# 16-bit lookups with one operand in PSUM, and the spreading of the routing weights four blocks sooner

### What is the reference?

```python
def _peer(h, w_q, keys1, keys2, u, v):          # h: (1, 512, 1024)
    q = (h @ w_q).reshape(b, n, 8, 256)
    s1 = jnp.einsum('bnhd,kd->bnhk', q[..., :128], keys1)    # 128 keys
    s2 = jnp.einsum('bnhd,kd->bnhk', q[..., 128:], keys2)
    v1, i1 = lax.top_k(s1, 16)
    v2, i2 = lax.top_k(s2, 16)
    cand = (v1[..., :, None] + v2[..., None, :]).reshape(b, n, 8, 256)
    top_v, top_i = lax.top_k(cand, 16)
    e1 = jnp.take_along_axis(i1, top_i // 16, axis=-1)       # the lookups
    e2 = jnp.take_along_axis(i2, top_i % 16, axis=-1)
    ids = e1 * 128 + e2                                      # of 16384 experts
    wts = jax.nn.softmax(top_v, axis=-1)
    ...
        ue = jnp.take(u, idx, axis=0)
        act = jnp.einsum('td,tkd->tk', hx, ue)
        coef = w * jax.nn.gelu(act, approximate=False)
        ve = jnp.take(v, idx, axis=0)
        return jnp.einsum('tk,tkd->td', coef, ve)
```

### What does the change do?

The lookups work on whole token blocks in 16 bits (two halves of the heads in 32 bits before): one operand of the comparison and of the product lies in PSUM, the other in SBUF, and the hits go to SBUF. The constants of the comparison are copied to PSUM once. The ids are formed with the second key copied to PSUM, and the sparse weights are written by the softmax's product instead of by a copy; both copies of the second key count as search steps. PART_A falls from 48 to 44, and with it EXP_AT from 43 to 39 and the transposes from block 46 to 42; the gathers are due from block 12 on instead of 13, in the same rhythm, and the last spreads begin at block 110 instead of 111.

```diff
@@ -94,11 +94,11 @@
...
 FEW_STEP = NU // TOK_STEP
-PART_A = 48
+PART_A = 44
 EXP_AT = PART_A - 5
...
 PART_END = PART_A + FEW_STEP // 7 * 8 + FEW_STEP % 7
-FEW_AT = 111
+FEW_AT = 110
@@ -133,7 +133,7 @@
...
 SEARCH_ROWS = ((0,) * 7, (0,) * 7, (2,) * 6 + (1,), (2,) * 6 + (1,))
-SEARCH_AT = ((17, 13), (30, 13))
+SEARCH_AT = ((15, 11), (27, 11))
 EARLY_ROWS = 2
@@ -231,7 +231,7 @@
...
     for k in range(U_ROWS):
-        due = 13 + 6 * k // 5 if k < FIRST_ROWS else max(first[-1], used[k] - 5)
+        due = 12 + 6 * k // 5 if k < FIRST_ROWS else max(first[-1], used[k] - 5)
         behind = row_behind(k)
@@ -342,7 +342,9 @@
...
...
         blk_raw = [at(f"blk_raw{i}", (rD, rD + 4 * K, rC, rC + 4 * K)[i], [D]) for i in range(U_RING)]
-        tif = at("tif", rB + 10 * K, [2, PH, TOPK])
+        key_of = at("key_of", rB + 10 * K, [2, PH, TOPK], F16)
+        place = at("place", rB + 11 * K, [2, PICKS, 2], F16)
+        hit = at("hit", rJ + 4 * K, [PICKS, TOPK], F16)
         g_buf = at("g_buf", rD + 8 * K, [G_BUFS, NU])
@@ -430,11 +432,11 @@
...
         iota_b = small("iota_b", [P], F16)
-        iota_k = small("iota_k", [TOPK])
+        iota_k = small("iota_k", [TOPK], F16)
...
         mask = small("mask", [HEADS, P])
-        row_start = small("row_start", [TOPK])
+        row_start = small("row_start", [TOPK], F16)
         low_bits = small("low_bits", [1], U32)
@@ -462,12 +464,16 @@
...
         few_wide = y_banks[:, 2, :]
-        eq = ps[:, 2:4, :].rearrange("p b n -> p (b n)").rearrange("p (h k a) -> p h k a", h=PH // 2, k=TOPK)
         cp_at = ps[:, 4, :].bitcast(U32).rearrange("p (r k) -> p r k", r=4)
         at_f32 = ps[:, 4, :].rearrange("p (r h k) -> p r h k", r=4, h=PH)
-        cpf = ps[:, 5, 0:2 * PICKS].rearrange("p (r k) -> p r k", r=2)
+        cpf = ps[:, 5, 0:PICKS]
+        second_key = ps[:, 4, 0:PICKS]
+        mark_words = ps[:, 5, PICKS:PICKS + TOPK].bitcast(U32)
+        marks = ps[:, 5, PICKS:PICKS + TOPK].bitcast(F16).rearrange("p (r i) -> p r i", r=2)
+        key_words = ps[:, 5, 0:PICKS].bitcast(U32)
+        keys_at = ps[:, 5, 0:PICKS].bitcast(F16).rearrange("p (r h i) -> p r h i", r=2, h=PH)
         ids_of = ps[:, 5, 2 * PICKS:4 * PICKS].rearrange("p (r h k) -> p r h k", r=2, h=PH)
-        sums_of = ps[:, 3, 0:TB * PH]
+        sums_of = ps[:, 5, 0:TB * PH]
...
@@ -589,8 +595,8 @@
...
         per_first = 5 * (1 + 2 * PH)
-        per_rest = 5 + 5 * (1 + PH) + 5 + 6 + 1 + 4 * 3 + 1
-        search_steps = PH * 5 * (1 + 2 * IN_QUERIES) + (TB - IN_QUERIES) * per_first + TB * per_rest
+        per_rest = 5 + 5 * (1 + PH) + 5 + 10 + 2 * 3
+        search_steps = PH * 5 * (1 + 2 * IN_QUERIES) + (TB - IN_QUERIES) * per_first + TB * per_rest + 4
@@ -1751,27 +1757,30 @@
...
                 top_of = at_f32[:, 1, :, 0]
-                step(dve.tensor_copy(cpf[:, 0, :], cp[:]), False)
-                step(dve.tensor_copy(cpf[:, 1, :], cp_at[:, 0, :]), False)
+                step(dve.tensor_copy(cpf, cp[:]), False)
+                step(dve.tensor_copy(place[:, 1, :, :], cp_at[:, 0, :].unsqueeze(2).broadcast_to([P, PICKS, 2])), False)
                 step(dve.tensor_copy(top_of, first[:, :, 0]), False)
                 step(dve.tensor_copy(ids_of, ti[k][:]))
-                step(dve.tensor_copy(tif[:, 1, :, :], ids_of[:, 1, :, :]), False)
-                step(dve.tensor_copy(tif[:, 0, :, 0:1], ids_of[:, 0, :, 0:1]), False)
-                step(dve.tensor_tensor(tif[:, 0, :, 1:TOPK], ids_of[:, 0, :, 1:TOPK], ti[k][:, 0, :, 0:TOPK - 1],
+                step(dve.tensor_copy(place[:, 0, :, :], cpf.unsqueeze(2).broadcast_to([P, PICKS, 2])), False)
+                step(dve.tensor_copy(key_of[:, 1, :, :], ids_of[:, 1, :, :]), False)
+                step(dve.tensor_copy(key_of[:, 0, :, 0:1], ids_of[:, 0, :, 0:1]), False)
+                step(dve.tensor_tensor(key_of[:, 0, :, 1:TOPK], ids_of[:, 0, :, 1:TOPK], ti[k][:, 0, :, 0:TOPK - 1],
                                        ALU.subtract), False)
...
                                        top_of.unsqueeze(2).broadcast_to([P, PH, TOPK]), ALU.subtract))
+                step(dve.tensor_scalar(key_words, key_of[:].rearrange("p r h i -> p (r h i)").bitcast(U32), 0, None,
+                                       ALU.bitwise_or))
                 for half in range(2):
-                    for g in range(2):
-                        heads, of = slice(g * PH // 2, (g + 1) * PH // 2), slice(g * PICKS // 2, (g + 1) * PICKS // 2)
-                        by_pick = eq.rearrange("p h k a -> p (h k) a")
-                        shape = [P, PICKS // 2, TOPK]
-                        step(dve.tensor_tensor(by_pick, cpf[:, half, of].unsqueeze(2).broadcast_to(shape),
-                                               (iota_k if half else row_start)[:].unsqueeze(1).broadcast_to(shape),
-                                               ALU.is_equal if half else ALU.is_ge))
-                        step(dve.tensor_tensor(eq, eq, tif[:, half, heads, :].unsqueeze(2).broadcast_to(
-                            [P, PH // 2, TOPK, TOPK]), ALU.mult))
-                        step(dve.tensor_reduce(picks[:, half, tb, of], by_pick, AX, ALU.add))
+
+                    by_two = hit[:].rearrange("p k (i two) -> p k i two", two=2)
+                    shape = [P, PICKS, TOPK // 2, 2]
+                    step(dve.tensor_tensor(by_two, place[:, half, :, :].unsqueeze(2).broadcast_to(shape),
+                                           marks[:, half, :].rearrange("p (i two) -> p i two", two=2).unsqueeze(1).broadcast_to(shape),
+                                           ALU.is_equal if half else ALU.is_ge))
+                    by_head = hit[:].rearrange("p (h k) i -> p h k i", h=PH)
+                    step(dve.tensor_tensor(by_head, by_head, keys_at[:, half, :, :].unsqueeze(2).broadcast_to(
+                        [P, PH, TOPK, TOPK]), ALU.mult))
+                    step(dve.tensor_reduce(picks[:, half, tb, :], hit[:], AX, ALU.add))
                     between()
...
@@ -1785,14 +1794,15 @@
...
+            for half, starts in enumerate((row_start, iota_k)):
+                words = mark_words[:, half * TOPK // 2:(half + 1) * TOPK // 2]
+                step(dve.tensor_scalar(words, starts[:].bitcast(U32), 0, None, ALU.bitwise_or), half)
             for i, tb in enumerate(TOP_ORDER):
                 search(tb, i, rows_between(SEARCH_ROWS[i]))
-                if tb == TD:
-                    dve.scalar_tensor_tensor(ids[:], picks[:, 0, tb, :], 128.0, picks[:, 1, tb, :], ALU.mult,
-                                             ALU.add).then_inc(ids_done, 1)
-                if tb == TD - 1:
-                    dve.scalar_tensor_tensor(few_ids[:], picks[:, 0, tb, :], 128.0, picks[:, 1, tb, :], ALU.mult,
-                                             ALU.add).then_inc(ids_done, 1)
+                if tb in (TD, TD - 1):
+                    step(dve.tensor_copy(second_key, picks[:, 1, tb, :]))
+                    dve.scalar_tensor_tensor((ids if tb == TD else few_ids)[:], picks[:, 0, tb, :], 128.0, second_key,
+                                             ALU.mult, ALU.add).then_inc(ids_done, 1)
             assert n[0] == search_steps, (n[0], search_steps)
@@ -1801,10 +1811,13 @@
...
             dve.wait_ge(soft_step, 2)
-            pw = picks[:, 2, :, :].rearrange("p b (h k) -> p (b h) k", h=PH)
-            dve.tensor_tensor(pw, pw, sums_of.unsqueeze(2).broadcast_to([P, TB * PH, TOPK]), ALU.mult).then_inc(soft_step, 1)
-            dve.wait_ge(soft_step, 3)
-            dve.tensor_copy(sp_w[:], picks[:, 2, TD, :]).then_inc(sp_w_done, 1)
+            pw = picks[:, 2, 0:TD, :].rearrange("p b (h k) -> p (b h) k", h=PH)
+            dve.tensor_tensor(pw, pw, sums_of[:, 0:TD * PH].unsqueeze(2).broadcast_to([P, TD * PH, TOPK]),
+                              ALU.mult).then_inc(soft_step, 1)
+            dve.tensor_tensor(sp_w[:].rearrange("p (h k) -> p h k", h=PH),
+                              picks[:, 2, TD, :].rearrange("p (h k) -> p h k", h=PH),
+                              sums_of[:, TD * PH:TB * PH].unsqueeze(2).broadcast_to([P, PH, TOPK]),
+                              ALU.mult).then_inc(sp_w_done, 1)
...
                 return row.unsqueeze(2).broadcast_to([P, ND, 2])
```

### What did one profiled run look like?

How to read it: one execution, slowest core, us unless ns; L and a number is a source line. 1 busy time by engine, 2 the same in 40 slices (tenths; PEclk the granted TensorE clock), 3 DMA queues, 4 the chain that set the end, 5 groups by cost and what they waited for, 6 DMA issues and landing times.

```text
span 1424.1 us, 22569 instructions
## 1 busy us (share of the span) xinstructions
PE 1396.8 (98%) x8225; PEld 1227.4 (86%) x8225; DVE 1204.0 (85%) x2671; ACT 586.9 (41%) x888; POOL 774.1 (54%) x541
## 2 busy tenths in 40 slices
PE   8999999999999999999999999999999999999998
PEld 4888877788899999999999999788888888888886
DVE  5787869767899979999996797888888888898987
ACT  4433144633434434555554443443433333333333
POOL 0230100014569996655657855487876776777760
PEclk9999999999999999999999999999999999999999
DMA  9872333225369998899999979999999999999993
GB/s 376 308 276 90 119 134 102 61 74 165 98 209 330 322 318 283 297 392 388 382 404 387 396 295 359 399 413 416 418 416 369 390 410 402 407 403 406 414 401 152
DMA packets 165061, 440.82 MB, mean 310 GB/s; under 512 B 14832, under 2 KB 63728, under 8 KB 164976
## 3 DMA queue, kind: packets, MB, share of 16 engines
q1 hardware_dynamic: 74048, 195.52, 37.2%
q0 software_dynamic: 51264, 186.67, 34.1%
q10 hardware_dynamic: 39664, 57.58, 10.8%
HBM read 398.40 MB, written 41.29 MB: 309 GB/s over the span
## 4 chain that ended last, share of the span: by engine, by line
PE 74%; DVE 10%; DMA 8%; ACT 3%; POOL 2%; issue 2%; SPq 1%; another core or an unknown queue 0%; ACTq 0%; DVEq 0%; POOLq 0%
PE ps L1979 23%; PE ps L1980 23%; PE ps L1981 23%; DMA blk_raw<-u_t 5%; DVE rows L1730 2%; PE ps L2386 1%; DMA rows<-u_nat,ids 1%; DVE ws_lo L1891 1%; DMA ada_w<-w_ada 1%; ACT ws_hi L1116 1%; PE ps L2325 1%; DMA rows<-u_nat,few_row_ids 1%; POOL rows L788 1%; PE ps L1996 1%; DVE one_plain L1855 0%
## 5 line engine op out<-in xcount | busy, mean ns | idle before, releaser
L1979 PE MATMUL ps<-vs_hi,coef_hi 128*128 128x512 f32 x768 | 299.0, 389 | 2.0 <-DVE coef_lo L1936 2.0
L1980 PE MATMUL ps<-vs_lo,coef_hi 128*128 128x512 f32 x768 | 298.8, 389 | 0.0
L1981 PE MATMUL ps<-vs_hi,coef_lo 128*128 128x512 f32 x768 | 298.8, 389 | 0.0
L1979 PE MATMUL ps<-hT_hi,ws_hi 128*128 128x320 f32 (+1 forms) x832 | 275.0, 331 | 3.6 <-DVE ws_lo L1891 2.3
L1981 PE MATMUL ps<-hT_hi,ws_lo 128*128 128x320 f32 (+1 forms) x832 | 269.9, 324 | 0.0
L1980 PE MATMUL ps<-hT_lo,ws_hi 128*128 128x320 f32 (+1 forms) x832 | 269.9, 324 | 0.0
L1730 DVE CUSTOM_DVE_ANT_0 rows<-rows,ps 128x1024 f32<-128x1024 f32 x192 | 226.4, 1215 | 26.5 <-DMA rows<-u_nat,ids 15.3
L823 POOL TENSOR_TENSOR vs_lo<-blk_raw,vs_hi 128x1024 fp32r<-128x1024 f32 x60 | 144.8, 2413 | 84.1 <-DVE coef_lo L1936 83.8
L788 POOL DMA_INDIRECT rows<-u_nat,ids x128 | 144.4, 1128 | 56.4 <-DVE sp_act L1730 26.7
L1170 ACT ACTIVATE vs_hi<-blk_raw 128x1024 fp32r<-128x1024 f32 x128 | 135.0, 1055 | 92.5 <-PE ps L1981 83.1
L1979 PEld LDWEIGHTS ps<-vs_hi,coef_hi 128*128 128x128 f32 x768 | 144.1, 188 | 32.8 <-DVE coef_lo L1936 2.8
(11 more groups left out here) (359 smaller groups left out, 2695.3 us busy)
## 6 DMA issues: line engine op xcount, KB each, us to landing
blk_raw<-u_t SPq DMA_DIRECT2D x128, 512.0 KB
blk_raw<-v_nat SPq DMA_DIRECT2D x128, 512.0 KB
g_dram<-g_buf ACTq DMA_DIRECT2D x124, 160.0 KB
grp_g<-g_dram ACTq DMA_DIRECT2D x31, 640.0 KB
w_dram<-w_stage SPq DMA_DIRECT2D x32, 512.0 KB
grp_w<-w_dram ACTq DMA_DIRECT2D x31, 512.0 KB
part_w<-w_ada POOLq DMA_DIRECT2D x24, 512.0 KB, 6.0
raw<-w_in SPq DMA_DIRECT2D x20, 512.0 KB, 6.2
```

The lines of the kernel that those rows point to most:

```text
L1979: pe.matmul(o, lh, rh, start=start, stop=False, skip_group_check=True)
L1980: pe.matmul(o, lh, rl, start=False, stop=False, skip_group_check=True)
L1981: return pe.matmul(o, ll, rh, start=False, stop=stop, skip_group_check=True)
```

### How fast was the old version?

| | |
|---|---|
| time, median of 3 runs | 1423.77 us (1423.36 to 1425.74) |
| span of the profiled execution | 1424.1 us |
| busy in the span: TensorE, VectorE, GpSimd, ScalarE | 98%, 85%, 54%, 41% |
| TensorE idle from 395 to 520 us (blocks of u, no spreading) | 0.0 us |
| TensorE idle from 520 to 545.5 us | 2.3 us |
| TensorE idle from 545.5 to 900 us (spreading, to the first blocks of v) | 6.9 us |
| TensorE idle from 1000 to 1400 us (blocks of v) | 0.0 us |
| granted clock of TensorE in each of these stretches | 1.00 of full speed |

### What did the forecast say?

The prediction took TensorE to set the time, waiting for the softmax ahead of the transposes. From 1423.8 us, 16.7 lost and 3 won back gave 1437.5 us, range 1430 to 1443, slower with a chance of 0.90.

### Did it help?

The kernel now needs 1.0% more time.

| | before | after |
|---|---|---|
| median of 6 runs each, beside each other | 1426.12 us (1423.36 to 1432.68) | 1439.66 us (1438.25 to 1447.24) |
| ratio | 1 | 1.0101, 95% interval 1.0077 to 1.0124 |
| span of the profiled execution | 1424.1 us | 1437.9 us |
| VectorE busy in the span | 1204.0 us | 1183.5 us |
| TensorE idle ahead of the transposes | 2.4 us | 19.0 us |

The account below looks back on a forecast made before the run.

Parts of the forecast that it names:

- The main cause: Ahead of the transposes, TensorE waits 19.1 us for the softmax instead of 2.4: 16.7 us lost.
- The link through ScalarE's list: Row 27's gather follows block 44, whose rounding stands behind the exponential: 15.9 us from the exponential's start to the transposes.
- The first link: Ahead of the softmax, the exponential also waits for row 25, due behind block 42's rest: about 530.4 earliest, estimate 532.5.
- Won back: Of TensorE's 6.9 us of idle time behind the transposes, 3 us are won back.
- way to the other side: Ahead of the transposes, row 27 lands in time, the wait vanishes, later waits shrink 2 us: 1419.5 us; faster had 0.06.

### Why was the prediction right, and which of its steps were off?

It said 1437.5 us, slower with a chance of 0.90; the changed kernel took 1439.66 us, within the range, and the wait of TensorE ahead of the transposes, which it put at 19.1 us, measured 18.96. Against the runs of the kernel before the rise was forecast as 13.7 us and measured as 13.5 (1426.12 to 1439.66). The terms one by one:

**The main cause.** The transposes wait for the softmax. TensorE multiplies at the same pace before and after, so having them four blocks of u sooner pays only if the softmax comes 14.1 us sooner. It came 2.95 us later (the transposes start at 548.55 instead of 545.60), because the gathered rows that VectorE reduces ahead of the softmax follow the blocks that GpSimd works off (2.4 us of rest and 1.1 us of gather for each, at 3.52 us a block), and were moved by one block while the transposes were moved by four, and because the last of these rows now stood behind the exponential in ScalarE's order, which cost 10 of the 19 us. TensorE stood for 19.0 us instead of 2.4. This is shown from three sides: with the new lookups in the old schedule the wait vanishes and the kernel takes 0.9954 of the time before; with the old lookups in the new schedule the wait is 24.4 us and the ratio 1.0125; with nothing but the exponential moved behind one more rounding in ScalarE's list, the wait is 8.9 us and the ratio 1.0045.

**The link through ScalarE's list: right.** ScalarE takes the softmax's exponential and the rounding of the blocks of u in one order. Row 27, the last gathered row ahead of the softmax, is issued behind the rest of block 44, whose rounding stands behind the exponential. From the exponential's start to the transposes the prediction put 15.9 us; it took 13.8 (534.76 to 548.55). The next rounding came 1.6 us after the exponential's start instead of 3.0, as the ids that ScalarE sends off in between were ready by then, and the gather took 5.7 us instead of 6.45 with its issue. Taking this link away won 10 us of the wait.

**The first link: named wrongly.** The prediction let the arrival of row 25, two rows before the last, hold the exponential back, to 530.4 at the earliest (the terms that it gives add up to 529.95), and put the exponential at 532.5. VectorE never waited for row 25; only its reduction and the copy of the second key stand ahead of the exponential, with 1.5 us. It waited for row 22, five rows before the last, whose gather took 7.24 us (508.80 to 516.06), and behind it came the conversions, both lookups and rows 23 to 25, so the exponential began at 534.76. This error of 2.3 us and the 2.1 us of the link behind it cancelled; that the wait came out within 0.2 us is luck to that extent.

**The clock: missing in the sum.** Behind the wait TensorE's granted clock was 0.50, its lower level of 1.2 GHz (549 to 553 us), against 1.00 in all stretches of before. Its nine transposes took 2.18 us instead of 1.20, and the first matmuls behind them followed each other at 0.27 us instead of 0.15. From the first transpose to the first spreading matmul it took 14.15 us (548.55 to 562.70) where it took 11.61 before (545.60 to 557.21): 2.5 us lost.

**Won back: undersized.** The prediction gave 3 us of TensorE's later idle time back; from 560 to 915 us it idled for 1.7 us instead of 6.9 from 545.5 to 900, so 5.2. The sum of the two traces is 16.6 + 2.5 - 5.2 = 13.9 us, and the spans differ by 13.8. So here too two errors, 2.5 and 2.2 us, nearly cancelled in the forecast. What shortened the later waits stays open. It does not come with the schedule as such: from the first spreading matmul on, over the same work, the idle time was 1.7 us in the changed kernel and 6.8 before, but 4.1 with the exponential one block later and 5.9 with the old lookups in the new schedule.

**The lookups.** The prediction's way to the other side was that the wait vanishes and the freed VectorE takes 2 us off the later waits, for 1419.5 us (1419.4 by its terms). With the old schedule the new lookups do about this: the wait is gone and the later idle time is 4.2 us instead of 6.8. But they do not make the rows come sooner. From 400 to 640 us VectorE waited for gathered rows for 7.7 us before, for 22.9 with the new lookups in the old schedule and for 28.0 in the changed kernel: most of the 19 to 20 us that the lookups freed on VectorE turned into waiting under either schedule.

### What carries over to other kernels?

Ahead of moving a stage sooner, list everything its first instruction waits for, and look for what each of these is tied to: here rows of a gather were tied to the block count, and GpSimd, with 2.4 us of rest and 1.1 us of gather in the 3.52 us of a block, issued these rows at most one for each block, so work saved on VectorE did not move them. An engine that runs its list in order turns one blocking wait into a delay of everything behind it; moving the exponential behind the next rounding took 10 us off a wait of 19. Judge such a change by the wait that it is meant to remove, and price a new wait of TensorE with the slow matmuls behind it (1.4 to 2.7 us here).

### What did the runs show of the hardware?

A wait of 2.4 us of TensorE left its granted clock at 1.00; waits of 8.9, 19.0 and 24.4 us (the last with the old lookups in the new schedule) were each followed by the lower level, a granted clock of 0.50: the nine transposes took 2.18 us in all three, against 1.20 us, and 320 columns 0.27 us, against 0.15. From the first transpose to the first spreading matmul the time lost was 2.7 us behind the wait of 8.9 (538.27 to 552.60), 2.5 behind that of 19.0 and 1.4 behind that of 24.4 (554.93 to 567.92), so a longer wait did not cost more clock here. The Trainium skill, "TensorE: Matmul & The Clock Gate", Part 1, says that an idle engine falls to half of its pulses, 1.2 instead of 2.4 GHz; the trace agrees, with a granted clock of 0.50 and 0.27 against 0.15 us.

With 16-bit operands, one in PSUM and one in SBUF, VectorE's comparison and product handled 2048 elements in 1.22 us, the time that 1024 elements in 32 bits took (1.23). The Trainium skill, "VectorE: DVE Perf Modes", "Why PSUM operands drop a tier", says that an operand in PSUM still leaves the mode that handles two packed 16-bit values at once; these rows agree.
